# Prefix of an eight-core decode step: the scale row and the gate totals go through DRAM by transfers that ScalarE issues, and the inverse's levels touch only the even blocks' columns

## The edit

Five parts, all in the prefix:

- The row of scales of steps 1 to 15: ScalarE writes its 256 scales to a scratch tensor in DRAM from the norm, 4 bytes at a time, and later reads them back on all 128 partitions. VectorE's diagonal, TensorE's matmul and ScalarE's copy of it are left for step 0 only.
- The suffix sums are taken for each tile by itself, so the third 256-column matmul goes.
- The totals: row 0 of the suffix sums is each tile's total. ScalarE takes its exponential on one partition (512 elements), writes it to DRAM, and reads it back with the channels on the partitions, as one total for each tile. The four matmuls of one column go. VectorE's subtraction on the same bank waits for the exponential.
- The state of HGRN2 is brought forward tile by tile: its eight matmuls write separate outputs for each tile, and VectorE makes four short steps instead of two.
- In levels 1 to 4 the matmuls, the copy and the subtraction take only the columns of the even blocks of 2^k (16 of 32 columns); the number of matmuls stays.

```diff
@@ -1456,7 +1456,10 @@
...
         eye_d = sb("eye_d", [P, D])
-        SB, SC, eglC = sb("SB", [P, 2, D]), sb("SC", [P, 2, D]), sb("eglC", [P, 2])
+        SB, SC, eglC = sb("SB", [P, 2, D]), sb("SC", [P, 2, D]), sb("eglC", [P, TILES, 2])
+        total_row = ls[0:1, :, 0:BW]
+        scales_dram, totals_dram = (nc.dram_tensor(name, shape, F32, kind="Internal").ap() for name, shape in
+                                    (("scales", [2, TOKENS]), ("totals", [1, TILES * BW])))
...
@@ -1505,6 +1508,13 @@
...
+        def row_ready(eng, s):
+            if s:
+                need(eng, "row_in", s - 1)
+            else:
+                need(eng, "first_row", 0)
         def free(eng, name, s):
...
@@ -1581,6 +1588,12 @@
...
         def by_unit(ap):
             return ap.rearrange("p (u n) -> p u n", u=UNITS)
+        def even_blocks(t, k):
+            return t[:, :, :].rearrange("p u (n a s) -> p u n a s", a=2, s=2 ** k)[:, :, :, 0, :]
+        half_Z = Z[:, 0:UNITS // 2, :].rearrange("p u (a n) -> p (u a) n", a=2)
@@ -1759,11 +1772,10 @@
...
-            def row(s):
-
-                need(pe, "diag_ready", s)
-                bank_free(pe, "row", s)
-                done(mm(bank_of["row", s][:, 0:TOKENS], ones[:, :], diag, start=True, stop=True), "row_ps")
+            def first_row():
+                need(pe, "diag_ready", 0)
+                done(mm(turned[:, 0, 0:TOKENS], ones[:, :], diag, start=True, stop=True), "row_ps")
@@ -1772,35 +1784,25 @@
...
                 out = bank_of["suffix", s]
-                mm(out[:, BW:], suffix, ls[:, 1, 0:BW], start=True, stop=True)
-                mm(out[:, 0:BW], suffix, ls[:, 0, 0:BW], start=True, stop=False)
-                done(mm(out[:, 0:BW], ones[:, :], ls[:, 1, 0:BW], start=False, stop=True), "suffix_ps")
-
-            def total_sums(s):
-
-                need(pe, "ls_ready", s)
-                bank_free(pe, "total", s)
-                for pair in range(2):
-                    for t in range(TILES):
-                        last = mm(bank_of["total", s][:, pair:pair + 1], ls[:, t, pair * P:(pair + 1) * P], ones[:, 0:1],
-                                  start=(t == 0), stop=(t == TILES - 1))
-                done(last, "total_ps")
+                for t in range(TILES):
+                    last = mm(out[:, t * BW:(t + 1) * BW], suffix, ls[:, t, 0:BW], start=True, stop=True)
+                done(last, "suffix_ps")
             def hgrn_state(s):
...
                 bank_free(pe, "dsc", s)
-                for h in range(H):
-                    for t in range(TILES):
-                        cols = slice(h * D, (h + 1) * D)
-                        last = mm(bank_of["dsc", s][h % 2 * D:(h % 2 + 1) * D, h // 2 * D:(h // 2 + 1) * D], kg[:, t, cols], vC[:, t, cols],
-                                  start=(t == 0), stop=(t == TILES - 1))
+                for t in range(TILES):
+                    for h in range(H):
+                        cols, to = slice(h * D, (h + 1) * D), (t * 2 + h // 2) * D
+                        last = mm(bank_of["dsc", s][h % 2 * D:(h % 2 + 1) * D, to:to + D], kg[:, t, cols], vC[:, t, cols],
+                                  start=True, stop=True)
                 done(last, "dsc_ps")
...
             def turn(s):
...
                 need(pe, "kvc_ready", s)
-                need(pe, "row_ready", 0) if s == 0 else free(pe, "solved_ready", s)
+                need(pe, "first_row", 0) if s == 0 else free(pe, "solved_ready", s)
                 for t in range(TILES):
@@ -1843,12 +1845,12 @@
             def level_z(s, k):
...
                 need(pe, "X_ready", s, k)
-                done(each_chunk(z_out, CHUNK, Am[:, k, :, :], X), "z_ps")
+                done(each_chunk(z_out, CHUNK // 2, Am[:, k, :, :], even_blocks(X, k)), "z_ps")
             def level_xz(s, k):
...
                 need(pe, "Y_ready", s, k)
-                done(each_chunk(xz_out, CHUNK, Y, Z), "xz_ps")
+                done(each_chunk(xz_out, CHUNK // 2, Y, half_Z), "xz_ps")
...
@@ -1947,6 +1951,8 @@
...
                     need(act, "values_in", s - 2 - KV_FROM)
+                if 3 <= s < SAMPLE_STEP:
+                    need(act, "row_in", s - 3)
                 tiles = -(-tokens_in(s) // P)
@@ -1956,10 +1962,24 @@
...
                 done(do(own, own, ACT.Exp, scale=-0.5), "rstd_ready")
-
-            def row(s):
-                need(act, "row_ps", s)
-                done(do(rstd_row[:, s % 2, :], bank_of["row", s][:, 0:TOKENS], ACT.Copy), "row_ready")
+                if 1 <= s < SAMPLE_STEP:
+                    need(act, "rstd_ready", s)
+                    act.dma_start(scales_dram[s % 2].rearrange("(t p) -> p t", p=P), own,
+                                  allow_slow_non_contiguous=True).then_inc(S["row_out"][0], 16)
+            def row_in(s):
+                need(act, "row_out", s - 1)
+                if s >= 2:
+                    need(act, "kv_in", s - 2)
+                    if s - 2 >= KV_FROM:
+                        need(act, "keys_in", s - 2 - KV_FROM)
+                act.dma_start(rstd_row[:, s % 2, :], scales_dram[s % 2:s % 2 + 1, :].broadcast_to([P, TOKENS]))\
+                    .then_inc(S["row_in"][0], 16)
+            def first_row():
+                need(act, "row_ps", 0)
+                done(do(rstd_row[:, 0, :], turned[:, 0, 0:TOKENS], ACT.Copy), "first_row")
@@ -2018,10 +2038,22 @@
...
+            def first_of_tiles(s):
+                need(act, "suffix_ps", s)
+                done(do(total_row, bank_of["suffix", s][0:1, :].rearrange("o (t n) -> o t n", t=TILES), ACT.Exp), "total_in")
+                need(act, "total_in", s)
+                free(act, "eglC_ready", s)
+                act.dma_start(totals_dram.rearrange("o (t n) -> o t n", t=TILES), total_row).then_inc(S["totals_out"][0], 16)
+            def totals_in(s):
+                need(act, "totals_out", s)
+                free(act, "SC_ready", s)
+                act.dma_start(eglC[:, :, :], totals_dram.rearrange("o (t a p) -> p (o t) a", t=TILES, a=2),
+                              allow_slow_non_contiguous=True).then_inc(S["eglC_ready"][0], 16)
             def kept_keys(s):
-                need(act, "total_ps", s)
-                free(act, "SC_ready", s)
-                done(do(eglC[:, :], bank_of["total", s][:, 0:2], ACT.Exp), "eglC_ready")
                 need(act, "kx_ready", s)
@@ -2045,6 +2077,7 @@
...
             def factors(s):
+                totals_in(s)
                 need(act, "factor_in", s)
@@ -2064,7 +2097,10 @@
...
             def level_out(s, k):
                 need(act, "z_ps", s, k)
-                done(do(Z[:, :, :], by_unit(z_out), ACT.Copy), "z_ready")
+                if k < PRE_LEVELS:
+                    done(do(half_Z, by_unit(z_out[:, 0:UNITS * CHUNK // 2]), ACT.Copy), "z_ready")
+                else:
+                    done(do(Z[:, :, :], by_unit(z_out), ACT.Copy), "z_ready")
...
@@ -2136,13 +2174,10 @@
...
-            def diagonal(s):
-                need(dve, "rstd_ready", s)
-                free(dve, "row_ps", s)
-                if 2 <= s < STEPS + 2:
-                    need(dve, "decay_in", s - 2)
+            def first_diagonal():
+                need(dve, "rstd_ready", 0)
                 for t in range(TILES):
-                    done(ts(diag[:, t * P:(t + 1) * P], ident[:, :], rstd[:, s % 2, t:t + 1], None, M), "diag_ready")
+                    done(ts(diag[:, t * P:(t + 1) * P], ident[:, :], rstd[:, 0, t:t + 1], None, M), "diag_ready")
@@ -2154,14 +2189,14 @@
...
                     need(dve, "kv_ps", s, kv_turn(g, s))
-                    need(dve, "row_ready", s)
+                    row_ready(dve, s)
                     free(dve, "halo_ready", s) if s <= STEPS else dve.wait_ge(kv_out[n], 16 * (s - STEPS))
...
                     need(dve, "att_ps", s - KV_FROM, 1)
-                    need(dve, "row_ready", s)
+                    row_ready(dve, s)
                     if s > KV_FROM:
@@ -2199,6 +2234,7 @@
             def log_gates(s):
...
                 free(dve, "suffix_ps", s)
+                free(dve, "totals_out", s)
                 done(stt(ls[:, :, :], z[:, :, :], 0.0, lab[:, :, :], ALU.min, SUB), "ls_ready")
@@ -2210,16 +2246,19 @@
...
             def kept_keys(s):
                 need(dve, "suffix_ps", s)
+                need(dve, "total_in", s)
                 done(tt(kg, bank_of["suffix", s][:, :].rearrange("p (t n) -> p t n", t=TILES),
...
             def hgrn_state(s):
...
                 need(dve, "eglC_ready", s)
-                free(dve, "SC_ready", s)
-                for pair in range(2):
-                    done(stt(SC[:, pair, :], SC[:, pair, :], eglC[:, pair:pair + 1],
-                             bank_of["dsc", s][:, pair * D:(pair + 1) * D], M, A), "SC_ready")
+                for t in range(TILES):
+                    free(dve, "SC_ready", s) if t == 0 else need(dve, "SC_ready", s, 2)
+                    for pair in range(2):
```

(42 more changed lines are left out.)

## The program it belongs to

```python
x_row = x * rsqrt(mean(x * x) + eps) * norm_w          # RMSNorm, then p = h @ w_in
# B: gated DeltaNet in chunks: t_mat is unit lower triangular
t_mat = a_mat + eye(c)
u = triangular_solve(t_mat, vb); w = triangular_solve(t_mat, kb * exp(gc))
s = s * exp(g_last) + (k * exp(g_last - gc)).T @ (u - w @ s)
# C: HGRN2: the gates' log f, summed over time, per channel
f = lb + (1 - lb) * sigmoid(fr)                        # log_f = log(f)
s = s * exp(sum(log_f)) + (k * exp(sum(log_f) - cumsum(log_f))).T @ v
```

## Baseline

| what | value |
|---|---|
| time, median of 3 | 1278.87 us (1274.87 to 1280.37) |
| profiled execution, its own time | 1275.73 us |
| its span, slowest core (core 1) | 1273.9 us |
| spans of the eight cores | 1257.4 to 1273.9 us |
| PE busy | 1130.1 us, 89% of the span |
| PEld (weight loads) busy | 1005.5 us, 79% |
| DVE busy | 621.4 us, 49% |
| ACT busy | 465.3 us, 37% |
| POOL busy | 280.2 us, 22% |
| mean granted TensorE clock of that core | 0.920 |

### Profiler output for the unedited kernel

How to read it: one execution, slowest core, us unless ns; L and a number is a source line. 1 busy time by engine, 2 the same in 40 slices (tenths; PEclk the granted TensorE clock), 3 DMA queues, 4 the chain that set the end, 5 groups by cost and what they waited for, 6 DMA issues and landing times. The chain is left out here.

```text
span 1273.9 us, 48253 instructions; the slowest of 8 cores (1257.4 to 1273.9 us)
## 1 busy us (share of the span) xinstructions
PE 1130.1 (89%) x21822; PEld 1005.5 (79%) x21822; DVE 621.4 (49%) x1386; ACT 465.3 (37%) x994; POOL 280.2 (22%) x302
## 2 busy tenths in 40 slices
PE   3899999999999999999999999699976564798867
PEld 3799889989999999999999999688865453567644
DVE  3756566655355263553535321244237536736444
ACT  3535543543433334433343320332153320615522
POOL 0243144214131240412304100010104211200210
PEclk8799999999999999999999999799986557689979
DMA  7412221211302112021110214273000001754531
GB/s 191 121 66 86 52 76 47 85 36 36 85 5 83 52 36 85 3 84 45 44 56 32 81 33 152 78 214 109 5 23 4 6 14 54 243 169 130 180 108 68
DMA packets 77095, 98.11 MB, mean 77 GB/s; under 512 B 13195, under 2 KB 64841, under 8 KB 76754
## 3 DMA queue, kind: packets, MB, share of 16 engines
q1 hardware_dynamic: 73082, 89.65, 23.3%
q0 software_dynamic: 2464, 4.99, 1.1%
q10 hardware_dynamic: 1344, 0.38, 0.1%
HBM read 80.08 MB, written 15.48 MB: 75 GB/s over the span
## 5 line engine op out<-in xcount | busy, mean ns | idle before, releaser
L1724 PE MATMUL p_pj<-p_x_high,p_w_high 128*128 128x256 f32 x672 | 202.5, 301 | 21.3 <-DVE p_w_low L2132 21.3
L1724 PE MATMUL p_pj<-p_w_high,p_x_high 128*128 128x256 f32 (+1 forms) x672 | 207.3, 308 | 2.2 <-DVE p_w_low L2132 2.1
L1724 PE MATMUL p_pj<-p_w_low,p_x_high 128*128 128x256 f32 (+1 forms) x672 | 191.5, 285 | 0.3 <-issue 0.3
L1724 PE MATMUL p_pj<-p_w_high,p_x_low 128*128 128x256 f32 (+1 forms) x672 | 191.5, 285 | 0.0
L1724 PE MATMUL p_pj<-p_x_high,p_w_low 128*128 128x256 f32 x672 | 190.6, 284 | 0.0
L1724 PE MATMUL p_pj<-p_x_low,p_w_high 128*128 128x256 f32 x672 | 190.4, 283 | 0.0
L1724 PEld LDWEIGHTS p_pj<-p_x_high,p_w_high 128*128 128x128 f32 x672 | 128.7, 192 | 25.6 <-issue 21.5
L1724 PEld LDWEIGHTS p_pj<-p_w_high,p_x_high 128*128 128x128 f32 x672 | 128.3, 191 | 9.3 <-DVE p_w_low L2132 1.9
L1724 PEld LDWEIGHTS p_pj<-p_w_low,p_x_high 128*128 128x128 f32 x672 | 128.8, 192 | 0.8 <-issue 0.5
L1724 PEld LDWEIGHTS p_pj<-p_x_low,p_w_high 128*128 128x128 f32 x672 | 128.9, 192 | 0.5
L1724 PEld LDWEIGHTS p_pj<-p_x_high,p_w_low 128*128 128x128 f32 x672 | 128.6, 191 | 0.0
(11 more groups left out here) (660 smaller groups left out, 2368.5 us busy)
## 6 DMA issues: line engine op xcount, KB each, us to landing
p_x_raw<-in_x_fm SPq DMA_DIRECT2D x32, 512.0 KB, 5.7
p_x_rows<-in_x_rows SPq DMA_DIRECT2D x16, 1024.0 KB
work<-in_w_in SPq DMA_DIRECT2D x6, 1024.0 KB, 9.8
work<-in_w_in SPq DMA_DIRECT2D x12, 512.0 KB, 8.1
att_rows<-p_rows SPq DMA_DIRECT2D x20, 256.0 KB, 2.5
wo<-in_w_out SPq DMA_DIRECT2D x6, 512.0 KB, 6.6
c_kT<-att_rows SPq DMA_DIRECT2D x10, 256.0 KB, 6.3
p_rows<-in_w_in SPq DMA_DIRECT2D x8, 256.0 KB, 6.4
```

Of the source, the lines that this page charges most:

```text
L1724: last = mm(out, lhs[a], rhs[b], start=start and n == 0, stop=stop and n == 2)
```

## Timing with the edit

New time over old: 1.0876, so slower.

The changed kernel takes 1388.51 us in the median of four executions (1385.97 to 1389.35) against 1276.87 us (1273.39 to 1280.37) for the kernel before in the same comparison: a ratio of 1.0876, 95% interval 1.0854 to 1.0898. It is 112 us slower, where 34 us faster was forecast.

The account below looks back on a forecast made before the run. TensorE was taken to bound the prefix, busy 53.35 us of a 54.00 us step. Removed matmuls 23 us, levels 10 and state matmuls 1 sum to 34 us, from 1278.9 to 1245 us, 8 times in 10 between 1228 and 1260.

Parts of the forecast that it names:

- the transfers through DRAM have slack: In the prefix: scales are wanted a third of a step or more later, totals a step later; no cost was counted.
- the granted clock of 1.00: In the prefix: TensorE busy for 53.35 us of a 54.00 us step, at a granted clock of 1.00.
- The strongest way to a slower kernel: Slow 4-byte transfers make scales or copies to Z late; TensorE waits 3 us or more a step, some 1290 us; slower 0.04.
- the 45 us that were set against the gain: TensorE waiting 3 us a step over 15 steps for late scales or copies, against 34 us gained.
- the totals: Four one-column matmuls leave TensorE's list in the prefix: 0.92 us a step over 14 steps, 12.9 us.
- the suffix sums: The third suffix matmul leaves TensorE's list in the prefix: 0.35 us a step over 14 steps, 4.9 us.
- the row: The scale row's 256 columns leave TensorE's list in the prefix: 0.35 us a step over 15 steps, 5.3 us.
- the levels: In 112 prefix groups, 16 fewer columns save 0.2 us each, at most 23 us; under half counted, 10 us.
- the 23 counted as nearly certain: TensorE's removed prefix matmuls: totals 12.9 us, suffix 4.9 us and scale row 5.3 us.
- VectorE and ScalarE half idle: In a prefix step of 54.00 us, VectorE has 25.48 and ScalarE 19.90 us of work, given as slack for the transfers.

## Looking back

### Why the prediction was wrong

**The step that failed: that the transfers through DRAM have slack and so cost nothing.** The prediction asked only whether their results come in time, and after the first step they mostly do: in the trace of the changed kernel the read-back of the scales lands 4.6 us (median) after its issue and that of the totals 2.5 us. The forecast of 34 us less was the sum of the removed matmuls, with the transfers at nothing. What it left out is what the transfers do to everything else.

The main cause of the measured 112 us is the store of the scales: 256 elements of 4 bytes, written with sixteen completions into adjacent words of DRAM in each of 15 steps. Added to the kernel before with nobody reading it, this store alone took the time from 1282.91 to 1387.94 us (one execution). The same store with its elements 512 bytes apart took 1279.13 us (one execution). With the rest of the change kept and only the row made by the matmul again, the ratio to the kernel before fell from 1.0876 to 1.0047.

**How it reaches TensorE.** After such a store TensorE stops within groups of small matmuls where no semaphore is waited for, up to 9.4 us at a time; the longest stall began 9.1 us after the store's issue, whose completions came 12.2 to 18.6 us after it. The store slows what else the core transfers: with the store unread, 226 of 3,680 packets of 4,096 bytes on SyncE's queue took over 2 us, up to 11.1 us, and none did in the kernel before or with the elements spread out.

Two things point at the supply of TensorE's instructions. They arrive in packets of 16,384 bytes on a DMA queue of their own, 171 of them for 43,304 matmul and weight-load records and some 580 others, that is 256 instructions each. Between 60 and 790 us none of these packets took over 1.8 us on core 6 of the kernel before (one of 120 did on its core 1, 2.2 us), and 18 of 104 did on core 6 of the changed kernel, the longest 6.0 us; with the unread store it was 15 of 105, with the same store spread out 1 of 119. And with the unread store, 9 of the 18 "issue" stalls of 0.8 us or more begin within one instruction of the same place in a block of 256, the place where core 1 of the kernel before has three of its four "issue" gaps over 0.3 us. The Trainium skill, page "Runtime: NRT & Kernel Launch", section "Instruction fetch mechanics", says that an engine's instructions are refilled in blocks of 16 KiB, 256 instructions, through a DMA queue that its sequencer drives; size and number agree with this trace. Its remark that this is mostly hidden fits the kernel before, where the longest "issue" gap of core 1 up to the sample's projections is 2.0 us.

Two things speak against the fetch as the whole account. The other 9 stalls begin elsewhere in a block, and in the changed kernel only 3 of 16 begin at that place. And in the stall of 8.12 us in the changed kernel the one instruction packet took 3.1 us, and TensorE went on 5.7 us after its recorded end. So that the store causes the stalls is shown; through what it does so is argued only. Nor is it shown what in DRAM or in the DMA engines makes adjacent 4-byte writes slow. The page "DMA: Bandwidth & Descriptors" of the Trainium skill, section "Specifications", has transfers under 512 B done by read-modify-write; that the spread store, whose elements are just as small, does no harm shows that size alone is not it. Nor was the store tried on one core alone, so what the eight cores' stores do to each other is open.

**The clock adds to the price.** The prediction took the granted clock of 1.00 as given. After a stall of 8.12 us the clock stood at 0.50 for the next 6 us, and the projections' matmuls started 0.21 us apart instead of 0.12. Over the prefix of the slowest core the clock was 0.92. TensorE was busy there for 25 us more than before although some 27 us of its work had gone, so the lower clock cost some 50 us by estimate, beside 84 us more of idle time. The kernel before, idle in its prefix for 10.5 of 732 us, had a granted clock of 1.00 to lose.

**The strongest way to a slower kernel was named with the wrong mechanism.** It was put as late scales or late copies, 3 us a step, 1290 us, with a chance of 0.04. Single 4-byte elements were indeed the trouble, but for the greater part through stalls that no dependence carries, and with lost clock on top, so the price was more than twice the 45 us that were set against the gain. Late scales did hold the work up as it had described, but in the first step only (below).

**The work removed was sized well for the totals, the suffix sums and the row, and too high for the levels.** From start to start the totals gave 0.91 us a step, the third suffix matmul 0.43 (0.35 was counted) and the row 0.35, some 24 us in all against the 23 counted as nearly certain. The levels, inverted with 16 instead of 32 columns, were counted at 10 us from a comparison of groups of 32 and of 64 columns. But those groups also differ in the size of their weight blocks, and going from 32 to 16 columns with the same 32 matmuls changed a group only from 0.682 to 0.656 us: 3 us in all, and with the levels changed alone the ratio to the kernel before was 0.9988 (0.9965 to 1.0011).

**A second wait was missed: the exponential on the path of VectorE.** The prediction called VectorE and ScalarE half idle, and so did not look where in their lists the new exponential and the wait for it stand. With the row made by the matmul again and the rest of the change kept, ScalarE was at the tanh and its two table loads in five steps, VectorE stood idle for the exponential of one row (5.41 us in one of them), and TensorE waited 2.6 us for VectorE, 13.0 us in all; the changed kernel itself has the same five waits, 12.9 us. With VectorE also put ahead of ScalarE again, these waits were gone and the ratio fell from 1.0047 to 0.9936 (0.9908 to 0.9963). That is what the remaining parts of the change are worth, about 8 us of the 22 us that their start-to-start times add up to. Some 9 us went into idle time elsewhere in the prefix, and the prefix ended 12 us earlier; where the last 4 us went, behind the prefix, the runs do not say.

**The first step, where the scales did come late.** In the changed kernel the read-back of step 1 stands right behind its store, which is slow. ScalarE waits for the store (8.3 us on the slowest core), VectorE for the read-back (17.1 us there, 16.7 to 18.8 us on the eight cores), and TensorE waits 5.2 and 10.5 us, once each, for ScalarE and for GpSimd, which stand behind them. So some 16 of the 94.7 us of idle time came by the way that the prediction had called the strongest against it. No later step has a wait of over 1 us for these transfers. This was only read from the trace and not isolated by a run.

### What to carry to other kernels

A transfer that nobody waits for is not free. Before small data goes through DRAM, look at its layout there: single elements of 4 bytes in adjacent words cost this kernel 105 us, and 512 bytes apart nothing that was measured. Try the transfer alone, unread, in the kernel before. Then read the "issue" waits of the densest instruction stream and the granted clock, not only the transfer's own latency. And a new operation on a half-idle engine is priced by its place in that engine's list and by who waits behind it, not by the engine's load.

### What the runs showed of the hardware

- 256 writes of 4 bytes to adjacent words had their sixteen completions 12.2 to 18.6 us behind the issue in one step; 512 bytes apart all had landed after at most 5.7 us. A read-back of 512 elements of 4 bytes landed in 2.5 us (median), and a kernel that kept it, with the row made by the matmul and VectorE ahead of ScalarE, was faster than the kernel before (ratio 0.9936).
- The recorded time of such a packet (28 ns at most) and the share of the DMA engines (1.8% for the whole queue) tell nothing of this. The landings do, and so do the packets of the core's other queues: with the unread store, packets of 4,096 bytes of SyncE's took up to 11.1 us instead of 1.3 us at most.
- TensorE can stop in the middle of a group with no semaphore in it, for up to 9.4 us after such a store. Late instructions are the likely reason for a part of these stalls, by the place where they begin; this is not shown. The Trainium skill, page "DMA: Bandwidth & Descriptors", section "Issuing engines are not separate DMA queues", says that what different engines issue runs on the same 16 DMA engines; these runs fit that, with ScalarE's store on one queue and longer packets on SyncE's and on that of TensorE's instructions.
- Small fp32 matmuls of 32 by 32 weights cost 0.66 us for 32 of them with 16 columns and 0.68 us with 32: between these two the count is nearly all of the price.
